# A new opening and an early gate tile in a two-block transformer kernel on one Trainium2 core

### What is the reference?

```python
def first_block(x, c, ctx, c_ctx, ada_w, ada_b, norm_mix_g, w_in, ...):
    silu_c = jax.nn.silu(c)
    silu_cc = jax.nn.silu(c_ctx)[None]
    for l in range(DEPTH):
        mod = jnp.split((silu_c @ ada_w[l] + ada_b[l])[:, None, :], N_MOD, axis=-1)
        mod_c = jnp.split((silu_cc @ ada_w[l] + ada_b[l])[:, None, :], N_MOD, axis=-1)
        t_ctx = mixer_inputs(modulate(rmsnorm(xc, norm_mix_g[l]), mod_c[0], mod_c[1]), w_in[l], ...)
        t_lat = mixer_inputs(modulate(rmsnorm(x, norm_mix_g[l]), mod[0], mod[1]), w_in[l], ...)
        ...
def mla(b_lat, b_ctx, cos, sin, g_cq, w_uq, g_ckv, w_ukv, ctx_queries):
    qh = (rms_norm(c_q, g_cq) @ w_uq).reshape(b, s, HB, NOPE_B + ROPE_B)
    kvh = (rms_norm(c_kv, g_ckv) @ w_ukv).reshape(b, s, HB, NOPE_B + V_B)
    kr_l = apply_rope(kr_l, cos, sin)
    ...
def merge_branches(u, ys, w_branch, w_gate, b_gate, w_o):
    gates = jax.nn.sigmoid(u @ w_gate + b_gate).reshape(*u.shape[:-1], N_BRANCH, D_MODEL)
    proj = jnp.einsum('bsnc,ncd->bsnd', jnp.stack(ys, axis=-2), w_branch)
    return jnp.sum(gates * proj, axis=-2) @ w_o
```

### What was edited?

Two things are changed.

*The opening.* SP now issues the input first, then six modulation tiles, two projection tiles, the last two modulation tiles and the rest. All eight modulation tiles have the layout `adan`, shift and scale alike. Each is multiplied by TensorE with the roles of the operands swapped: the SiLU vectors, padded to 32 columns, are the weights and 256 columns of the tile stream through; chunk kk of the eight goes to the 32-column strip kk mod 4 (`first_tile_pe`). ACT copies the four strips' partial sums out (`rows`), and a small product with a picking matrix adds the strips and turns the result into columns (`first_turn_pe`). DVE's dots are gone. The spreading products are four of 512 columns, the second set waits until ACT has emptied the first one's banks, and ACT's squares and TensorE's norm steps stand between the tiles.

*MLA.* Gate tile 0 of this branch is computed inside the down projections, in pieces between the steps of the two norms. The query norm's sums are moved ahead of the key-rope projection. The gate result is stored to DRAM (`gs`) and loaded back in the last quarter of attention; attention's free slots take gate tile 1, and the merge computes tiles 2 and 3.

```diff
-NFIRST = 4
+NFIRST = 8
...
+    sp.e.dma_start(k.X[:, :, 0:TX], k.dram["xT"]).then_inc(*sp.inc("x_in", "x", by=16))
+    sp.e.dma_start(k.X[:, :, TX:T], k.dram["ctxT"]).then_inc(*sp.inc("x_in", "ctx", by=16))
     for t in range(NFIRST):
-        sp.e.dma_start(k.first_cols[t][:], k.dram["adan"][t]).then_inc(*sp.inc(f"cols_in{t}", t, by=16))
-        sp.e.dma_start(k.first_rows[t][:], k.dram["ada"][t]).then_inc(*sp.inc(f"rows_in{t}", t, by=16))
-    fill_raw(k, 2)
+        if t == NFIRST - 2:
+            fill_raw(k, 2)
+        sp.e.dma_start(k.first[t][:], k.dram["adan"][t]).then_inc(*sp.inc(f"first_in{t}", t, by=16))
...
+def first_tile_pe(k, t):
+    pe, tile = k.pe, view(k.first[t][:], KC)
+    pe.wait_ge("setup", "cpad")
+    pe.wait_ge(f"first_in{t}", t)
+    if t >= 2:
+        pe.wait_ge("first_rows", t - 2)
+    for kk in range(KC):
+        g = 32 * (kk % 4)
+        ins = pe.e.matmul(first_bank(k, t)[g:g + 32, :], k.cpad[:, kk, :], tile[:, kk, :], start=kk < 4, stop=kk >= 4,
+                          skip_group_check=True)
+    ins.then_inc(*pe.inc("mm", ("first_rows", t)))
...
 def first_pe(k):
+    pe, s = k.pe, k.n1.s
+    broadcast_pe(k, 0)
+    first_tile_pe(k, 0)
+    first_tile_pe(k, 1)
+    broadcast_pe(k, 1)
+    for t in range(2, NFIRST):
+        first_tile_pe(k, t)
+        first_turn_pe(k, t - 2)
+        if t == 5:
+            sums_pe(k, s)
+        if t == 6:
+            rows_pe(k, s, 0)
+        if t >= 5:
+            keep_clock(k, k.B[0], 2)
+    first_turn_pe(k, NFIRST - 2)
+    first_turn_pe(k, NFIRST - 1)
+    keep_clock(k, k.B[0], 2)
...
 def mla_down_pe(k, A):
...
+    stats_pe(k, A.nq_.s)
     for r, region in enumerate(BOTH):
         ins = project(k, B[2 + r][:, 0:region[1]], tile, KC, 128, k.U, region)
         ins.then_inc(*pe.inc("mm", ((tag, "kr"), r), *([("tile", tile.j)] if r else [])))
-    pe.wait_ge("loaded", (tag, "cq", 1))
+    rows_pe(k, A.nq_.s, 0)
+    gate = view(take(k, (A.l, "gate", 1, 0)), KC)
     pe.wait_ge("loaded", (tag, "ckv"))
...
+    gate_part(0, 0, 0, 4)
+    rope_pe(k, A.kr, 96, k.r96, B[2], (tag, "kr"))
+    stats_pe(k, A.nkv.s)
+    ins = gate_part(0, 0, 4, KC)
+    if A.ctx_out:
+        ins = gate_part(0, 1, 0, KC)
+    ins.then_inc(*pe.inc("mm", ((tag, "early"), 0)))
+    gate_part(1, 0, 0, 2)
     pe.wait_ge("roped", (tag, "kr"))
-    plain_pe(k, A.nkv)
+    rows_pe(k, A.nkv.s, 0)
+    ins = gate_part(1, 0, 2, KC)
+    if A.ctx_out:
+        ins = gate_part(1, 1, 0, KC)
+    ins.then_inc(*pe.inc("mm", ((tag, "early"), 1), ("tile", gate.j)))
...
 def mla_down_pool(k, A):
...
+    g.wait_ge("xs", ("out", A.l))
+    for i in range(2):
+        g.wait_ge("gate_raw", ((tag, "early"), i))
+        g.e.dma_start(k.dram["gs"][:, i, 0:A.qw], A.gsave[i][:, 0:A.qw]).then_inc(*g.inc("xs", ("gate", A.l), by=16))
```

More of the change, by code:

```diff
@@ L620, in first_plan @@
     k.cdg = m.sb("cdg", [128, 16, 128])
-    k.dots1 = Dots(k, "first", k.cs1)
+    k.four = m.sb("four", [128, 2 * D])
+    k.cpad, k.pick = m.sb("cpad", [128, KC, 32]), m.sb("pick", [128, 2])
     end, m.top = m.top, at
-    k.n1 = NormMod(k, "n1", k.X, k.sc1, k.MOD[0][:, 0:8, :], k.U, BOTH, sums_at=end, sums=6, rows=2)
+    k.n1 = NormMod(k, "n1", k.X, k.sc1, k.MOD[0][:, 0:8, :], k.U, BOTH, sums_at=end, sums=1, rows=2)
     k.n1.s.added = "sq_sum_pool"
@@ L733, in masks_dve, with first_bank @@
         v.e.memset(k.score[d][:], 0.0).then_inc(*v.inc("setup", ("score", d)))
-def first_pe(k):
[L737 to L751, removed]
+def first_bank(k, t):
+    return k.B[6 + t % 2][:, 0:256]
@@ L755, in first_act, with square, rows @@
 def first_act(k):
-    a = k.act
+    a, s = k.act, k.n1.s
     a.wait_ge("x_in", "x")
     a.wait_ge("x_in", "ctx")
-    for c in range(KC):
-        square_act(k, k.n1.s, c, k.X[:, c, :])
-    root_act(k, k.n1.s)
+    def square(c):
+        square_act(k, s, c, k.X[:, c, :])
+    def rows(t):
+        a.wait_ge("mm", ("first_rows", t))
+        a.e.activation(k.four[:, 256 * t:256 * t + 256], first_bank(k, t), ACT.Copy).then_inc(*a.inc("first_rows", t))
+    square(0)
+    square(1)
+    square(2)
@@ L762, in first_act @@
+    broadcast_act(k, 0)
+    square(3)
+    rows(0)
+    square(4)
+    rows(1)
+    square(5)
+    broadcast_act(k, 1)
+    square(6)
+    rows(2)
+    square(7)
+    for t in range(3, 6):
+        rows(t)
+    root_act(k, s)
     fill_hi(k, ahead(k, 0))
+    rows(6)
+    rows(7)
     norm_mod_act(k, k.n1)
@@ L3076, in attention_pool @@
     for i in range(len(A.items)):
+        if A.early and i == A.last(2) + 1:
+            early_back_pool(k, A)
         for slot in range(3):
@@ L3126, in gate_piece_pe @@
     if p == 0 and u == 0:
-        A.gate = view(take(k, (A.l, "gate", A.n, 0)), KC)
+        A.gate = view(take(k, (A.l, "gate", A.n, A.early)), KC)
     if u == 0:
@@ L3634, in mla_plan @@
     A.sg = A.sets[0][1]
+    A.graw = [m.over(top + i * 4 * T, f"graw{l}_{i}", [128, T], F32) for i in range(2)]
+    A.gsave = [A.sets[1][i][0] for i in range(2)]
     A.name = lambda A, g, p: mla_pieces(A, g)[p][0]
@@ L3770, in mla_piece_pe @@
         if g == 0:
-            pe.after((tag, "down"), "dve", "act")
+            pe.after((tag, "down"), "dve")
+            pe.wait_ge("gate_raw", ((tag, "early"), 0))
+    if g == 0 and p == 5:
+        pe.wait_ge("gate_raw", ((tag, "early"), 1))
     tile, j = A.tile, h % 4
@@ L4874, in layer_plan @@
     add((l, "ckv", 0), dram[f"ckv{l}"])
+    add((l, "gate", 1, 0), dram[f"gate{l}"][4])
     for i in range(2):
```

146 lines of the change are left out of this document (96 added, 50 removed).

### What did one profiled run look like?

How to read it: one execution, slowest core, us unless ns; L and a number is a source line. 1 busy time by engine, 2 the same in 40 slices (tenths; PEclk the granted TensorE clock), 3 DMA queues, 4 the chain that set the end, 5 groups by cost and what they waited for, 6 DMA issues and landing times.

```text
span 5014.7 us, 66337 instructions
## 1 busy us (share of the span) xinstructions
PE 4802.7 (96%) x27081; PEld 4079.2 (81%) x27081; DVE 3070.4 (61%) x5114; ACT 1872.7 (37%) x2812; POOL 1304.4 (26%) x1011
## 2 busy tenths in 40 slices
PE   7999999998999999999899999999999899989999
PEld 7888888788979898997678887888888678767787
DVE  4545455689947999996543535356666534445555
ACT  3444422233943333333442425232223443342332
POOL 1111000036944767763220013100000210130000
PEclk8999999999999999999899999999999999999999
DMA  4111124422567999995102110213322111212222
GB/s 165 51 47 61 42 76 151 166 88 76 219 226 280 366 362 356 361 344 182 53 24 69 39 64 28 89 68 118 110 111 102 45 56 63 73 34 101 92 93 76
DMA packets 161532, 642.52 MB, mean 128 GB/s; under 512 B 13888, under 2 KB 64080, under 8 KB 110672
## 3 DMA queue, kind: packets, MB, share of 16 engines
q1 hardware_dynamic: 116752, 473.48, 26.2%
q0 software_dynamic: 42400, 161.66, 8.6%
q10 hardware_dynamic: 2080, 3.15, 0.2%
HBM read 596.04 MB, written 36.70 MB: 126 GB/s over the span
## 4 chain that ended last, share of the span: by engine, by line
PE 83%; DVE 9%; ACT 3%; DMA 2%; issue 2%; POOL 1%; SPq 0%; DVEq 0%; ACTq 0%; POOLq 0%
PE banks L282 69%; PE banks L3175 3%; PE banks L3293 2%; DVE oa L2406 2%; PE banks L3266 2%; DVE low L231 1%; PE banks L1050 1%; ACT P L3210 1%; DMA X<-ctxT_in 1%; ACT high L216 1%; PE banks L408 1%; PE banks L361 1%; PE banks L982 1%; PE banks L1041 1%; DVE nt L533 1%
## 5 line engine op out<-in xcount | busy, mean ns | idle before, releaser
L231 DVE TENSOR_TENSOR low<-raw,high 128x2048 fp32r<-128x2048 f32 (+3 forms) x331 | 729.8, 2206 | 651.6 <-ACT high L216 635.5
L282 PE MATMUL banks<-UH,high 128*128 128x512 f32 (+2 forms) x2816 | 1042.3, 370 | 32.8 <-DVE UL L523 12.8
L282 PE MATMUL banks<-UH,low 128*128 128x512 f32 (+2 forms) x2816 | 1014.0, 360 | 0.0
L282 PE MATMUL banks<-UL,high 128*128 128x512 f32 (+2 forms) x2816 | 1013.5, 360 | 0.0
L216 ACT ACTIVATE high<-raw 128x2048 fp32r<-128x2048 f32 (+3 forms) x341 | 620.0, 1819 | 693.6 <-PE banks L282 325.5
L282 PEld LDWEIGHTS banks<-UH,high 128*128 128x128 f32 (+1 forms) x2816 | 532.5, 189 | 139.8 <-issue 50.6
L282 PEld LDWEIGHTS banks<-UH,low 128*128 128x128 f32 (+1 forms) x2816 | 533.2, 189 | 87.3
L282 PEld LDWEIGHTS banks<-UL,high 128*128 128x128 f32 (+1 forms) x2816 | 533.4, 189 | 78.9 <-issue 1.2
L282 PE MATMUL banks<-UpH,high 128*128 128x384 f32 (+1 forms) x1152 | 402.5, 349 | 7.1 <-POOL low L244 5.0
L282 PE MATMUL banks<-UpH,low 128*128 128x384 f32 (+1 forms) x1152 | 395.8, 344 | 0.0
L282 PE MATMUL banks<-UpL,high 128*128 128x384 f32 (+1 forms) x1152 | 395.6, 343 | 0.0
(11 more groups left out here) (452 smaller groups left out, 9725.5 us busy)
## 6 DMA issues: line engine op xcount, KB each, us to landing
raw<-uT_in SPq DMA_DIRECT2D x64, 1024.0 KB, 6.2
raw<-ev_in SPq DMA_DIRECT2D x64, 1024.0 KB, 7.9
raw<-up_in SPq DMA_DIRECT2D x44, 1024.0 KB, 4.8
raw<-ada_in SPq DMA_DIRECT2D x40, 1024.0 KB, 4.8
gd<-stage SPq DMA_DIRECT2D x12, 2048.0 KB, 7.2
gt<-gd SPq DMA_DIRECT2D x32, 768.0 KB, 13.3
side<-ada_in SPq DMA_DIRECT2D x24, 1024.0 KB, 9.7
raw<-gate_in SPq DMA_DIRECT2D x24, 1024.0 KB, 4.8
```

The lines of the kernel that those rows point to most:

```text
L231: v.e.tensor_tensor(k.low[j % RAW][:, 0:w], k.raw[j % RAW][:, 0:w], k.high[i % SPL][:, 0:w].bitcast(F32), ALU.subtract).then_inc(*v.inc("w ...
L282: ins = pe.e.matmul(out, x, y, start=start and i == 0 and j == 0, stop=stop and i == n - 1 and j == 2)
```

### How fast was the old version?

| | us |
|---|---|
| median of 3 runs | 5018.48 (5017.82 to 5022.23) |
| the profiled execution, its own time | 5016.35 |
| its span in the profile | 5014.7 |
| PE busy | 4802.7 |
| PEld busy | 4079.2 |
| DVE busy | 3070.4 |
| ACT busy | 1872.7 |
| POOL busy | 1304.4 |

### Did it help?

Faster: a run takes 0.9% less time than it did.

The changed kernel takes 4975.08 us in the median of 4 runs (4970.41 to 4982.16), against 5020.35 (5017.82 to 5024.02) of the kernel before on the same chip: a ratio of 0.991, 95% interval 0.9893 to 0.9928. The profiled execution took 4970.41, span 4969.0, against 5016.35 and 5014.7; the spans differ by 45.7 us.

What follows compares the result with a forecast made beforehand. It took TensorE, busy 96% of the span, as the bound. Gains of 18 (opening), 12.7 and 13.9 us (MLA layers 0 and 1) sum to 44.6, from 5016.35 to 4972 us; 4957 to 4990 was to hold 8 in 10.

Steps and rivals of the forecast that it cites:

- The opening: 18 predicted: Opening: first normalised chunk at 48 instead of 68 us, less some 2 for half clock; 18 us gained (6 to 27).
- the square of two strips' ratio: Opening: four strips take 0.27 of full-width time, from 0.52 for two; 2.2 us a tile at half clock, 1.1 at full.
- the transfers' path: Opening: loads through hgfb, 37.5 us, plus 5.3 for GpSimd's stores, then conversion and modulation, let the chunk start at 45.7.
- The cold start: Opening: half clock at the first projections takes some 2 us of the 20 us gain back.
- MLA, layer 0: Layer 0: 16.8 us leave the merge, the stretch grows 4.1, clock returns 2.6, query load and clock dip cost 1.4 and 1.2.
- MLA, layer 1: Layer 1: 11.2 us leave the merge, the stretch shortens 0.8, clock returns 2.9, query load costs 1.0; net 13.9.
- 0.8 waiting for the roped key: Layer 1's down stretch: VectorE is early enough, so TensorE waits only 0.8 us; stretch 18.7 instead of 19.5 us.
- (1): Rival, chance 0.20: half clock all through the opening, chunk at 59, opening gives 7 us, time 4983.
- (2): Rival, chance 0.14: MLA's stretch fills only in part, the wider tile lengthening ScalarE's and VectorE's chain; 14 us lost, 4986.
- (3): Rival, chance 0.03: strips do not overlap, 0.515 us a record at half clock; chunk at 106, time 5030, slower.
- (4): Rival, chance 0.10: better, clock up and stores out of the way, chunk at 41, clock kept in both layers; 4960.
- (5): Rival, chance 0.05: the opening's moved loads do nothing because transfers share anyway; MLA's part alone, 4990.

Runs made afterwards that it cites:

- e12: The changed kernel once more with nothing altered, against the kernel before: 4972.95 us against 5017.33, ratio 0.9913.
- e5: The changed kernel with all eight chunks of a modulation tile sent to one 32-column strip, one after the other: 4990.53 us, ratio 0.994 to the kernel before.
- e3: The changed kernel with the last two modulation tiles' copies and VectorE's addition ahead of hgfb's conversion: 4973.75 us, ratio 0.9908 to the kernel before.
- e4: The changed kernel with GpSimd's two stores of the spread vectors held until hgfb has landed: 4974.94 us, ratio 0.9912 to the kernel before.
- e7: The changed kernel with VectorE's subtraction of MLA's second head tile moved behind the key-value norm's scaling: 4977.64 us, ratio 0.9914 to the kernel before.
- e9: The changed kernel with the edits of e3, e4 and e7 together: 4975.17 us against 5023.17 of the kernel before, ratio 0.9908.
- e11: The kernel of e9 without the three pairs of clock-keeping products between the last modulation tiles: 4976.44 us, ratio 0.9908 to the kernel before.
- e8: The changed kernel with the gate tile in MLA's down projections but in one piece behind both norms: 4995.39 us, ratio 0.9947 to the kernel before.
- e10: The changed kernel with the input issued by ScalarE again, on its own queue: 4997.04 us, ratio 0.9948 to the kernel before.
- e6: The changed kernel with six instead of two clock-keeping products behind the last modulation tile and nine behind the last turns: 4975.64 us, ratio 0.991.

### Why was the prediction right, step by step?

The time came out close (4972 for 4975.08), and that was in part luck. The opening's sum was right with its two paths the wrong way round; one term, layer 1's, missed by 4.9 us, and stages that no term spoke of gave 4.3 of it back.

*The opening: 18 predicted, 18.0 in the profile (15.8 in e12, the same program).* Input landed at 14.0, at the late end of 11 to 14; GpSimd's last addition ended at 34.3 for 33. The strips cost 1.93 and 1.07 us a tile for 2.2 and 1.1, so the fourfold overlap taken from the square of two strips' ratio held. From the Trainium skill, TensorEngine Tiling (Array Packing), Key Properties, came the drain at a change of mode; the trace has the start of a strip tile and of the turn behind it 1.18 us apart (28.52 and 29.70), and the tile's 16 records are busy for 1.07 of it, so hardly more than 0.1 us can be a drain. The three strips' 2.38 from the Trainium skill, TensorE: Matmul & The Clock Gate, Part 3, would have been too slow here: the four strips of this case measured 3.4 times one strip (e5).

The step that failed is which path ends last. I put the transfers' path at 45.7 and TensorE's at 48, called the middle between full and half clock; the middle of 40 and 59 is 49.5, so the sum's own figure would have been 16.5 us for the opening. The profile has the two paths at 48.4 and, by e3 and e4, 44. TensorE's clock was up from 28 us to the wait at 43.6; why it came back at 28 is not shown (in e12 it fell once more, at 34 to 38). The loads were later than the 37.5 us for hgfb without the stores: e4 has 40.5; the stores took 4.1 of the 5.3 allowed; and the two row copies cost little by themselves but pass on the whole wait. That the chunk starts at 48.36 for 48 is luck: the path that was to end last ended 4 us early, and the other 2.7 us late. The cold start cost 1.6 for 2.

*MLA, layer 0: 12.7 predicted, 14.3.* The merge gave 16.9 for 16.8. The first head product starts at 2424.5 (rows below, from TensorE's timeline in layers 0 and 1) instead of 2441.1, 16.6 us earlier where the instructions ahead of the stage were 21.8 earlier: 5.1 lost for 5.3, the clock dip included. Behind it 0.9 came back for 1.2. The rest, 1.6, is not the change's: the profile before has a granted clock of 0.66 between 2500 and 2505 us, and the profile after 1.00 at the same place in the program; e12, the same program as the change, had 0.67 there and did not gain it.

```profile
2424.52 0.40 PE L282 MATMUL banks<-cqH,high 128*96 128x512 f32 x1
...
3908.99 0.39 PE L282 MATMUL banks<-cqH,high 128*96 128x512 f32 x1
```

*MLA, layer 1: 13.9 predicted, 9.0.* The merge gave 11.1 for 11.2. The term that failed is "0.8 waiting for the roped key": I had VectorE early enough, and did not follow its queue to the subtraction of the second head tile, which waits for a conversion behind the root of the very norm that it holds up. The first head product starts at 3908.99 instead of 3942.05, 33.1 us earlier where the instructions ahead were 35.2 earlier: 2.1 lost instead of 0.8 gained. Behind it 1.6 came back (1.9 predicted), and another 1.6 was lost before attention was under way. e7 takes the subtraction away and the layer then gains 3.8 up to attention, 1.1 over the 2.7 predicted. The table bears it out: layer 1 gains 14.9 to 15.1 in the three runs without the subtraction there (e7, e9, e11) and 9.0 to 11.4 in the eight others with the change's MLA (e8 aside). In e12 the wait is there (2.0 us) while the clock stays at 1.00, and the layer gains 11.3: about half of the miss is the wait and half the clock.

*The sum.* 18.0 + 14.3 + 9.0 is 41.3, not 44.6; the missing 4.3 to the 45.6 of the table lie in stages that were not changed (3.8 ahead of MLA 0, -0.9 between the layers, 1.4 behind MLA 1). The detour through DRAM cost nothing: no wait of TensorE in the merges is new. Of the signs named beforehand, ctx landed at 14.0 and not before 14, hgfb led the chain of waits without the squares, and layer 1's stretch was not dense.

*The rivals.* (1) did not happen: half clock lasted until 28 us only, and came back behind the wait at 43.6. (2) is layer 1, in part. (3) was excluded: 0.12 us a record at half clock, where 0.41 decides; e5 gives the serial price. (4) comes nearest to e9's trace (first chunk at 44 instead of 41, the wait in layer 1 gone), though not to its time. (5) is excluded by e10.

### What carries over to other kernels?

Where several loads feed one start, look for the last one needed and for what shares the DMA engines with it; order in a single queue was worth some 20 us here (e10), and the new products without it nothing. When a step is put between others on TensorE, follow each in-order queue that feeds it to its own waits: one subtraction on VectorE cost 3.6 to 5.9 us (e12, the change) of the 14.9 that layer 1 gives without it (e7). A gain of 4 to 9 us in one place of a kernel of 5 ms may be plain in the trace and still not show in the time, when the granted clock moves other stages by as much.

### What did the runs show of the hardware?

- Transfers of two queues share the DMA engines, and the order inside one queue keeps its place: ctx landed in 12.1 us at the head of SP's queue and in 38.9 on ScalarE's beside it; GpSimd's two stores took 10.8 us beside the last loads and 5.6 without them, and hgfb 25.9 and 22.0. By the Trainium skill, DMA: Bandwidth & Descriptors, Queues, rings and completion order, a DMA engine takes turns between the queues that have work, packet by packet. The rows agree that the queues share; that it goes by packets no run here shows.
- Products that keep the clock cost half as much again where it has already fallen (e6: 7.11 us for 4.6). Between the tiles the first projection is 0.9 us later without them (e11 against e9), but the clock fell there with them too (e12: 0.62 from 34 to 38 us).
- Over 2.2 ms of program that no edit touched, between the opening and MLA 0, the shift against the profile before moved by -3.4 (e11) to 11.5 us (e3). The largest piece of that is one place, where 56 one-column products (L361) stand between projections: TensorE is busy without a gap and yet at half clock, in the profile before, in that of the change and of every run here but e3. In e3 the same place was granted 1.00. Windows of the change and of e3:

```profile
816.00:840.00 24.00, 24.00 (x87) 21.25 (x86) 4.09 (x12) 6.12 (x7) 0.00 (x0) 0.51 0.10 41
```
```profile
804.00:828.00 24.00, 22.91 (x132) 19.61 (x131) 11.83 (x22) 9.84 (x12) 0.00 (x0) 1.00 0.48 175
```

What decides it is open; it was worth 10 us in that execution, more than what e3, e4 or e7 gained by their edits (4.2, 4.5 and 5.9 us).
